# Two result lines per token, one scatter-add per expert block, and closing statistics on ScalarE

**Trace summary.** How to read it: one execution, slowest core, us unless ns; L and a number is a source line. 1 busy time by engine, 2 the same in 40 slices (tenths; PEclk the granted TensorE clock), 3 DMA queues, 4 the chain that set the end, 5 groups by cost and what they waited for, 6 DMA issues and landing times.

```text
span 1877.0 us, 33114 instructions
## 1 busy us (share of the span) xinstructions
PE 1775.9 (95%) x7478; PEld 1247.1 (66%) x7479; DVE 1126.2 (60%) x1653; ACT 763.3 (41%) x1043; POOL 726.1 (39%) x753
## 2 busy tenths in 40 slices
PE   6999999998889999899999999999999999999966
PEld 1546454446754465478887888888888878888823
DVE  4751766403868644657628898563965784555428
ACT  0210111222230021356638788563865774655400
POOL 2000000004822224635545565554654554555513
PEclk9999999999999999999999999999999999999978
DMA  9752000011343323668648899673987897678794
GB/s 381 268 207 91 1 0 0 0 36 40 113 164 147 144 112 88 195 237 331 241 157 323 313 361 370 236 262 99 359 271 236 278 356 214 189 223 253 221 321 190
DMA packets 113533, 376.76 MB, mean 201 GB/s; under 512 B 34858, under 2 KB 35018, under 8 KB 102739
## 3 DMA queue, kind: packets, MB, share of 16 engines
q1 hardware_dynamic: 65696, 298.45, 41.8%
q0 software_dynamic: 46640, 73.57, 15.3%
q10 hardware_dynamic: 1156, 4.21, 0.6%
HBM read 349.31 MB, written 130.40 MB: 256 GB/s over the span
## 4 chain that ended last, share of the span: by engine, by line
PE 78%; DMA 6%; DVE 5%; issue 3%; ACT 2%; POOL 2%; SPq 1%; DVEq 1%; ACTq 1%; POOLq 0%
PE psum L1286 9%; PE psum L1288 8%; PE psum L1287 8%; PE psum L1029 7%; PE psum L1134 5%; PE psum L1273 4%; PE psum L1307 4%; PE psum L1305 4%; PE psum L1306 4%; PE psum L1038 4%; DMA raw_weights<-in_w_gu 4%; PE psum L1347 3%; PE psum L987 3%; PE psum L1069 3%; PE psum L1188 2%
## 5 line engine op out<-in xcount | busy, mean ns | idle before, releaser
L1796 DVE TENSOR_TENSOR split_weights<-raw_weights,split_weights (+1 forms) x366 | 428.1, 1220 | 34.0 <-ACT split_weights L692 32.2
L692 ACT ACTIVATE split_weights<-raw_weights (+1 forms) x366 | 364.2, 1062 | 21.0 <-SPq L491 12.1
L1286 PE MATMUL psum<-split_weights,split_rows 128*128 (+1 forms) x832 | 334.9, 402 | 0.6 <-DVE split_rows L1785 0.6
L1288 PE MATMUL psum<-split_weights,split_rows 128*128 (+1 forms) x832 | 325.5, 391 | 0.0
L1287 PE MATMUL psum<-split_weights,split_rows 128*128 (+1 forms) x832 | 324.1, 390 | 0.0
L692 ACT ACTIVATE arena<-psum 128x1024 f32<-128x1024 f32 (+4 forms) x200 | 161.3, 811 | 397.6 <-PE psum L1029 107.1
L655 POOL DMA_INDIRECT pair_rows<-arena,idxs x104 | 200.2, 1925 | 35.1 <-issue 31.7
L692 ACT ACTIVATE split_rows<-psum 128x256 fp32r<-128x256 f32 (+1 forms) x209 | 148.4, 710 | 153.4 <-PE psum L1294 150.7
L1288 PEld LDWEIGHTS psum<-split_weights,split_rows 128*128 128x128 f32 x832 | 156.2, 188 | 34.6
L1286 PEld LDWEIGHTS psum<-split_weights,split_rows 128*128 128x128 f32 x832 | 156.9, 189 | 29.6 <-DVE split_rows L1785 0.8
L1287 PEld LDWEIGHTS psum<-split_weights,split_rows 128*128 128x128 f32 x832 | 156.8, 188 | 29.8
(11 more groups left out here) (261 smaller groups left out, 2453.7 us busy)
## 6 DMA issues: line engine op xcount, KB each, us to landing
raw_weights<-in_w_gu SPq DMA_DIRECT2D x62, 2048.0 KB, 11.0
raw_weights<-in_w_dn SPq DMA_DIRECT2D x62, 1024.0 KB, 9.3
arena<-in_w_ada SPq DMA_DIRECT2D x12, 2048.0 KB, 8.8
arena<-pair_rows SPq DMA_DIRECT2D x16, 1024.0 KB, 11.1
arena<-in_toks SPq DMA_DIRECT2D x18, 512.0 KB, 9.8
arena<-job_rows SPq DMA_DIRECT2D x16, 512.0 KB, 3.7
arena<-in_w_vog SPq DMA_DIRECT2D x1, 4160.0 KB, 12.7
arena<-in_w_qk SPq DMA_DIRECT2D x1, 4096.0 KB, 17.8
```

Of the source, the lines that this page charges most:

```text
L692: return act.activation(o, i, ACT.Copy)
L1286: mm(bank(3 + p), xk, part(par, 0, 512 * k), start=(k == 0), stop=False)
L1288: ins = mm(bank(3 + p), xl, part(par, 0, 512 * k), start=False, stop=(k == 7))
L1796: tt(cols(wsplit, (1 - par) * (2 * WE) + (WE + 1024 * c), 1024), cols(raw, (1 - par) * WE + 1024 * c, 1024), high, ALU.subtract).then_inc( ...
```

**Old kernel.**

| what | value |
| --- | --- |
| time, median of 3 runs | 1880.53 us (1880.15 to 1880.54) |
| the profiled execution: its time, its span | 1878.81 us, 1877.0 us |
| busy share of PE, DVE, ACT, POOL | 95%, 60%, 41%, 39% |
| PE busy from 1000 to 1300 us (DMA share 0.81) | 297.14 us |
| PE busy from 1780 to 1804 us (DMA share 0.80) | 5.43 us |
| granted clock from 1804 to 1815 us, from 1815 to 1863 us | 0.71, 1.00 |
| last eviction ends | 1788.48 us |
| last store of pair rows issued, last add issued, landed | 1789.73, 1794.15, 1799.56 us |
| first matmul of the closing sum | 1804.65 us |
| last VectorE pass ends | 1872.30 us |

**Computes.**

```python
_, idx = lax.top_k(scores + router_bias, 8)             # 8 of 64 experts for each token
...
yb = lax.map(expert_block, (xb, block_e)).reshape(n_rows, d)
routed = jax.ops.segment_sum(yb * row_w[:, None], row_tok, num_segments=n_tok)
shared = (jax.nn.silu(sg) * su) @ w_shared_down
y = (routed + shared).reshape(bsz, n, d)
return layer_norm_affine(DEEPNORM_ALPHA * stream + gate * y, ln_g, ln_b)
```

**Patch.**

`pair_rows` with four lines per token becomes two tensors with one line per token each, for blocks of even and of odd number. The first starts as the shared expert's result and the second as zeros, which are written in the front of the kernel from a tile that is zeroed there. Each block is added to its tensor by one indirect DMA with addition. The DMAs that added the shared result to the residual go, and so does the scaling of the shared weights. The block's scatter is issued after the gather in place of before it. At the end two lines per token are summed, and ScalarE makes the sum and the sum of squares that VectorE made before; the output stores move from ScalarE's queue to SP's.

```diff
+            sp.wait_ge(S("cbuf_zero"), 1)
+            sp.dma_start(y_dram[1].rearrange("(t p) n -> p t n", p=P), at(D0, 1024).unsqueeze(1).to_broadcast([P, NTX, D])).then_inc(S("zero_out"), 16)
...
-                sp.dma_start(shared_dram[P * j:P * j + P, :], yB[:, j % 2, :]).then_inc(S(f"acc_out{j % 2}"), 16)
+                sp.dma_start(y_dram[0][P * j:P * j + P, :], yB[:, j % 2, :]).then_inc(S(f"acc_out{j % 2}"), 16)
...
-            for j in range(3):
-                add_shared(j)
...
             for q in range(64):
-                if q in (24, 40, 62):
-                    add_shared(3 + (24, 40, 62).index(q))
...
-            def scatter(b, p, nth):
+            def add_rows(b, p, nth):
 
                 pool.wait_ge(S("m_y"), b + 2)
-                pool.tensor_copy(idxs[:, 2 * p:2 * p + 2].unsqueeze(2), idxS[:, :].rearrange("p (v n) -> p v n", v=2)[:, :, bass.ds(b, 1)]).then_inc(S("idx_copied"), 1)
+                pool.tensor_copy(idxs[:, p:p + 1], idxT[:, bass.ds(b, 1)]).then_inc(S("idx_copied"), 1)
                 pool.wait_ge(S("idx_copied"), nth)
                 pool.sem_inc(S("passed"), 1)
-                pool.indirect_dma_start(out=y_dram[0:NSUM, :], out_offset=bass.IndirectOffsetOnAxis(ap=idxs[:, 2 * p:2 * p + 1], axis=0),
-                                        in_=yB[:, p], in_offset=None, bounds_check=NSUM - 1, oob_is_err=False).then_inc(S(f"stored{p}"), 16)
-
-            def add_rows(p, before):
-
-                pool.wait_ge(S(f"stored{1 - p}"), before)
-                pool.sem_inc(S("passed"), 1)
-                pool.indirect_dma_start(out=y_dram[0:NSUM, :], out_offset=bass.IndirectOffsetOnAxis(ap=idxs[:, 2 * p + 1:2 * p + 2], axis=0),
-                                        in_=yB[:, p], in_offset=None, bounds_check=NSUM - 1, oob_is_err=False, compute_op=ALU.add).then_inc(S(f"added{p}"), 16)
+                pool.indirect_dma_start(out=y_dram[p][:, :], out_offset=bass.IndirectOffsetOnAxis(ap=idxs[:, p:p + 1], axis=0),
+                                        in_=yB[:, p], in_offset=None, bounds_check=SEQ - 1, oob_is_err=False, compute_op=ALU.add).then_inc(S(f"added{p}"), 16)
...
-                    scatter(2 * i + p, p, 4 * i + (2 * p + 6))
                     pool.wait_ge(S("m_xb"), 2 * i + (p + 4))
-                    gather(bass.ds(2 * i + (p + 5), 1), 1 - p, 4 * i + (2 * p + 7))
-                    add_rows(p, 16 * i + (16 + 16 * p))
+                    gather(bass.ds(2 * i + (p + 5), 1), 1 - p, 4 * i + (2 * p + 6))
+                    add_rows(2 * i + p, p, 4 * i + (2 * p + 7))
...
             def y_evac(b, p):
                 act.wait_ge(S("block_done"), b + 2)
-                act.wait_ge(S(f"stored{p}"), 8 * (b - p) + 16)
                 act.wait_ge(S(f"added{p}"), 8 * (b - p) + 16)
                 copy(yB[:, p], psY).then_inc(S("m_y"), 1)
...
-                act.wait_ge(S("out_ready"), j + 1)
-                act.dma_start(out[P * j:P * j + P, :], yres[j]).then_inc(S("out_done"), 16)
+                act.wait_ge(S("y_ready"), j + 1)
+                act.activation(squares[j % 2], yres[j], ACT.Copy, accum_out=ysum[:, j:j + 1]).then_inc(S("y_step"), 1)
+                act.wait_ge(S("y_step"), 2 * j + 1)
+                act.activation(ymean[:, j:j + 1], ysum[:, j:j + 1], ACT.Copy, scale=-1.0 / D).then_inc(S("y_step"), 1)
+                act.wait_ge(S("y_step"), 2 * j + 2)
+                act.activation(squares[j % 2], yres[j], ACT.Square, bias=ymean[:, j:j + 1], accum_out=yvar[:, j:j + 1]).then_inc(S("y_mv"), 1)
...
+                pe.wait_ge(S(f"y_in{j}"), 32)
+                for half, src in enumerate((yres[j], yodd[j])):
                     for h in range(2):
                         o = psum[:, (0 if j % 2 == 0 else 1536) + 512 * h:(512 if j % 2 == 0 else 2048) + 512 * h]
-                        ins = mm(o, ident, ybuf[HALF * (j % 4) + k][:, 512 * h:512 * h + 512], start=(k == 0), stop=(k == HALF - 1))
+                        ins = mm(o, ident, src[:, 512 * h:512 * h + 512], start=(half == 0), stop=(half == 1))
...
-                link(stt(y, x1_in[j], ALPHA, y, ALU.mult, ALU.add))
-                moments(y, mv[:, 2 * j:2 * j + 2], "y_mv", hst[:, 8:20] if j % 2 else stats)
+                stt(y, x1_in[j], ALPHA, y, ALU.mult, ALU.add).then_inc(S("y_ready"), 1)
                 if j >= 1:
                     finish(j - 1)
```

More of the change, by code:

```diff
@@ L35 @@
 DE = 256
-NPAIR = SEQ * TOPK
-HALF = TOPK // 2
-NSUM = SEQ * HALF
 XW = D + NE
@@ L86, in constant_tiles @@
     c[:, C_HALF:C_HALF + 16] = -0.5
-    pair = TOPK * (p[:, None, None] + P * np.arange(8)[None, :, None]) + np.arange(TOPK)[None, None, :]
-    c[:, C_TOK:C_TOK + 64] = np.where(pair < NPAIR // 2, pair - NPAIR // 2, pair - NPAIR // 2 + 1).reshape(P, 64)
+    c[:, C_TOK:C_TOK + 64] = np.repeat(p[:, None] + P * np.arange(8)[None, :] + 1, TOPK, axis=1)
     c[:, C_P] = p
@@ L149, in build @@
         idxg = sb("idxg", 2, U32)
-        idxs = sb("idxs", 4, U32)
+        idxs = sb("idxs", 2, U32)
+        ysum, ymean, yvar = (sb(n_, NTX) for n_ in ("ysum", "ymean", "yvar"))
         zrow = sb("zrow", P, parts=RP)
@@ L256, in build @@
         mask_r = overlay("mask", C0 + 16384 + 2 * NOH * P + 2 * P, 512, F32R)
-        Ttmp = at(C0 + 16384, 256).rearrange("p (b n) -> p b n", b=2)
+        Ttmp = at(C0 + 16384, P)
         idxT = sb("idxT", P + 3, U32)
-        idxP = sb("idxP", P, U32)
-        idxS = sb("idxS", 2 * P, U32)
         tbl = sb("tbl", 2 * P + 2, I32, parts=1)
@@ L269, in build @@
         wsd = at(A0 + 6144, 2048).rearrange("p (k n) -> p k n", k=2)
-        g2S = at(C0 + 19008, 1024)
         wsplit = overlay("split_weights", A0, 4 * WE, F32R)
@@ L285, in build @@
         g2B, lg2, lb2 = (at(D0 - WE + i * 1024, 1024) for i in range(3))
-        ybuf = [at(A0 + 1024 * i, 1024) for i in range(4 * HALF)]
+        yodd = [at(A0 + 1024 * i, 1024) for i in range(8)]
+        squares = [at(A0 + 8192 + 1024 * i, 1024) for i in range(2)]
         yres = [at(A0 + 24576 + 1024 * i, 1024) for i in range(8)]
@@ L292, in build @@
         t_dram = nc.dram_tensor("t_rows", [SEQ, XW], F32, kind="Internal").ap()
-        shared_dram = nc.dram_tensor("shared_rows", [SEQ, D], F32, kind="Internal").ap()
-        y_dram = nc.dram_tensor("pair_rows", [NSUM + 2 * NBUF, D], F32, kind="Internal").ap()
-        pairs = y_dram[0:NSUM, :].rearrange("(t k) n -> t (k n)", k=HALF)
+        y_dram = [nc.dram_tensor(f"sum_rows{i}", [SEQ, D], F32, kind="Internal").ap() for i in range(2)]
+        spare = nc.dram_tensor("spare_rows", [NBUF, D], F32, kind="Internal").ap()
         grow = nc.dram_tensor("modulation_rows", [4, D], F32, kind="Internal").ap()
@@ L443, in _ @@
                     sp.dma_start(wsd, a["w_shared_down"].rearrange("(p k) n -> p k n", k=2)).then_inc(S("ws_in"), 16)
-                    sp.dma_start(g2S, grow[3:4, :].to_broadcast([P, D])).then_inc(S("g2_in"), 16)
                 if j >= 2:
@@ L505, in _ @@
             sp.dma_start(lb2, a["ln2_b"].to_broadcast([P, D])).then_inc(S("rows2_in"), 16)
-            sp.wait_ge(S("x1_sum"), 16 * (NTX - 2))
-            for j in range(NTX - 2):
+            for i in range(2):
+                sp.wait_ge(S(f"x1_out{i}"), 64)
+            for j in range(NTX):
                 sp.dma_start(x1_in[j], x1_dram[P * j:P * j + P, :]).then_inc(S("rows2_in"), 16)
-            sp.wait_ge(S("x1_late_sum"), 32)
-            for j in (NTX - 2, NTX - 1):
-                sp.dma_start(x1_in[j], x1_dram[P * j:P * j + P, :]).then_inc(S("x1_late_in"), 16)
             sp.wait_ge(S("experts_done"), 1)
[L513 to L517, removed]
-            for j in range(NTX):
-                load_pairs(j)
+            for j in range(NTX):
+                sp.dma_start(yres[j], y_dram[0][P * j:P * j + P, :]).then_inc(S(f"y_in{j}"), 16)
+                sp.dma_start(yodd[j], y_dram[1][P * j:P * j + P, :]).then_inc(S(f"y_in{j}"), 16)
+            for j in range(NTX):
+                sp.wait_ge(S("out_ready"), j + 1)
+                sp.dma_start(out[P * j:P * j + P, :], yres[j]).then_inc(S("out_done"), 16)
             sp.wait_ge(S("out_done"), 16 * NTX)
@@ L599, in _ @@
                 rstd_of((S("x1_mv"), j + 1), mvk[:, j % 2, 1:2], 2 + j % 2, "x1_rstd")
[L601 to L605, removed]
             pool.wait_ge(S("proj_done"), NTX)
             pool.memset(at(4 * WE, 2 * XW), 0.0).then_inc(S("prepared"), 1)
[L609 to L612, removed]
-            for j in range(3):
-                add_shared(j)
             for i in range(2):
-                pool.dma_start(y_dram[NSUM + i:NSUM + i + 1, :], cst[0:1, 0:D]).then_inc(S(f"stored{i}"), 16)
-                pool.dma_start(y_dram[NSUM + 2 + i:NSUM + 3 + i, :], cst[0:1, 0:D]).then_inc(S(f"added{i}"), 16)
+                pool.dma_start(spare[i:i + 1, :], cst[0:1, 0:D]).then_inc(S(f"added{i}"), 16)
             pool.wait_ge(S("route_step"), SLOTS_READY)
             for q in range(64):
-                if q in (24, 40, 62):
```

(61 more changed lines are left out.)

**Forecast.** TensorE was taken to bound the expert stage, with no gain there; 3.5 us from routing, 3.5 from the drain and 13.5 from the closing sum made 20.5 us gained, so 1860 us, range 1852 to 1870.

**Outcome.** Run time stayed within half a per cent, down by 0.41%.

| what | before | after |
| --- | --- | --- |
| time, median of 10 runs | 1880.76 us (1877.69 to 1883.19) | 1873.22 us (1865.79 to 1880.67) |
| profiled execution: time, span | 1878.81 us, 1877.0 us | 1865.79 us, 1863.6 us |

The ratio is 0.9959, with a 95% interval of 0.9943 to 0.9975: faster by 7.5 us, where 20.5 were forecast. The profiled execution after is the shortest of its ten, so its span shows more gain than the median.

The account below looks back on a forecast made before the run.

Parts of the forecast that it names:

- the expert stage: About 800 to 1780 us: TensorE sets the pace at about 9.35 us a block, scatters run beside it, no gain expected.
- whether an add lands before its buffer is needed: Expert blocks: an add of all rows lands in an estimated 9 us, before the eviction some 17 us later, nearly always.
- The rival in the prediction: Expert blocks: late adds stall evictions, TensorE loses 0.35 us in each of 104 blocks, 36 us, about 1896 us; slower 0.06.
- The closing sum: End of kernel: two lines per token halve TensorE's 58.0 us, VectorE then paces at some 5.5 us a tile; 13.5 us gained.
- The clock, named as a smaller risk: Closing sum: TensorE, idling between tiles, stays at the lower clock and the sum gains little; no size or own chance given.
- The drain: End of the expert stage: the last add starts 4.4 us earlier but carries twice the rows; 3.5 us gained.
- Routing: Before the experts: three shared adds between GpSimd's one-hots and three small VectorE steps go; 3.5 us gained.
- The zero fill: Front of the kernel: writing 4 MB of zeros should land before ScalarE first needs its source tile; no cost.

**Why the forecast had the direction right and the size wrong.**

**The step that failed: the expert stage was put down as no gain and no loss.** The prediction looked at one wait, whether an add lands before its buffer is needed, and there it was right: adds land in a median of 8.2 us against the 9 us estimated, and the eviction waited for one only once, 1.5 us. But an add costs DMA engine time too, and the weight loads need the same engines. With half of the routed rows stored and half added, a 4096-byte scatter packet held an engine for 282 ns in the mean; with all added, 399 ns; with all stored, 161 ns (medians of all added and all stored: 328 and 161 ns). So the queue of gathers and scatters rose from 25.8% to 30.5% of the engines with no more bytes, and where nearly every block has a new expert the weights came late: from 1010 to 1180 us a load of 2048 KB landed in a median of 13.3 us where it had taken 11.1. The expert stage went from 982.9 to 1004.0 us. Two thirds of the 21.1 us are TensorE waiting (12.7 us idle before, 26.5 us after). The rest, 7.3 us, are the same matmuls taking longer: the granted clock was 0.50 (1.2 GHz) in four stretches of the stage, 13.7 us in all, three of them after waits of 2.73 to 3.31 us, where before it was 1.00 throughout.

**The main cause, shown:** the addition of all rows. With the changed kernel's blocks stored and not added (which leaves the sums out), order and bytes the same, the stage was 982.2 us and the time 1852.2 us; with only every second block stored, 989.4 us and 1855.7 us. With the kernel before made to add in both scatters, its stage grew from 982.9 to 997.2 us and its time from 1877.8 to 1890.3 us. The Trainium skill, "Collectives: The Full Stack", section "The bandwidth ceiling: the fold count and why AG ≠ RS ≠ AR", says of the add in a ReduceScatter, a collective between cores, that it reads two sources through one ring and so moves data at about half the rate of a copy. The medians here, 328 against 161 ns, have the same ratio; no run here shows what an added packet reads. The Trainium skill, "DMA: Bandwidth & Descriptors", section "Issuing engines are not separate DMA queues", says that DMAs run on the same 16 engines and interleave, whichever engine started them. The trace agrees: from 1010 to 1180 us the weight load of 2048 KB, from SP's queue, takes 10.8 us in the median with all blocks of GpSimd's scatters stored and 13.3 us with all added.

**A second cause, shown, that the prediction passed over:** it noted that the scatter would be issued later, behind the gather, and gave it no price. On one chip the change took 1874.5 us, and 1864.2 us with the add ahead of the gather; the stage fell from 1004.4 to 992.5 us. The weight loads from 1010 to 1180 us landed in about the same median in both, 12.9 and 12.8 us, so how the order acts stays open. The two causes overlap: the add ahead of the gather gives back 11.9 us of the stage, every second block stored 14.6 us, together more than the 21.1 lost. Taking both away in one kernel was not tried.

**The rival in the prediction** named the place, adds under the weight loads, but not the way: it had evictions stall, in every block; in truth splits of weights were late in about a dozen steps, and the loss (21 us of the stage) was below its 36.

**The closing sum: right in mechanism, sized too low.** 13.5 us were forecast; first matmul to last VectorE pass went from 67.7 to 47.6 us, 20.1 us. VectorE became the limit as forecast, at 4.91 us a tile and not 5.5, which is 4.7 us in eight tiles. The latency through ScalarE and GpSimd was overestimated: it was 4.1 us for the first tile (1819.59 to 1823.65) and not 6, mostly because GpSimd's two steps took 0.30 and 0.55 us in the mean where they had taken 1.03 and 1.46. The rest is in the ends: the forecast's 54 us ran to the last store, the 67.7 us that it was held against only to the last VectorE pass. The clock, named as a smaller risk for this sum, did not stay low: 0.60 from 1806 to 1817 us, after TensorE had idled, then 1.00 and 0.97, though TensorE was busy only 12.27 of the 20 us from 1830 to 1850.

**The drain: sized too low.** 3.5 us were forecast; last matmul of the experts to first matmul of the sum went from 17.2 to 10.7 us, 6.5 us. The add was issued sooner, as forecast, but it was not slower: the last one landed in 3.30 us, with all rows, where the one before took 5.41 us with half. The residual rows, which before were still waiting for the shared adds and were loaded beside it, had been loaded by then; no run tried this alone.

**Routing: half shown.** 3.5 us were forecast for the shared adds that GpSimd no longer issues between its one-hots, and for three small steps of VectorE. First to last one-hot matmul took 37.0 to 37.2 us in six executions with the changed routing, 39.7 and 39.6 us in the two with the old one: 2.5 us. But the stage began anywhere from 791.9 to 797.8 us in the executions with the changed routing and at 799.2 and 792.8 us with the old one, so what reaches the expert stage can't be told from the spread of the earlier stages.

**The zero fill: right.** The 4 MB of zeros written in the front were forecast to hold nothing up. The fill ran from 117.5 to about 130 us, and TensorE was busy 46.72 us of the 50 from 100 to 150 us in both traces.

In sum, in the profiled executions 26.6 us were gained in the drain and the closing sum and 7.3 by an earlier start of the expert stage, and 21.1 were lost in it; of the 13 us left, the median of ten runs shows 7.5. That the direction came out right is in part luck: the 20.5 us forecast would not have covered the 21.1 lost, had the drain and the closing sum not brought 9.6 us more than forecast.

**What to carry to other kernels.**

A DMA that adds in DRAM should be priced as engine time on all queues, not only by whether it lands in time for its own buffer: an added row cost twice a stored one here. Before trading a store and an add for one full add, look for stretches where the DMA share is near 1 and ask who else waits there. If a scatter must add, try it at the earliest point: 10 us hung on whether it went ahead of or behind the gather. And count what a wait does to TensorE's clock: some 5 of the 21 us lost in the stage were matmuls that ran longer after the waits.

**What was not expected.**

- GpSimd's small steps on 128 numbers took 301 and 553 ns in the mean in the closing stage after, 1025 and 1456 ns before, on the same shapes, though the first of them does one multiplication more after; other VectorE passes ran beside them. The cause was not isolated.
- Storing everything (19.2% of the engines for gathers and scatters, scatter behind the gather) gives the stage the same length as half stored with the store first (25.8%): 982.2 and 982.9 us. The share alone does not set the length: 992.5 us at 29.3% with the add first, 1004.4 us at 30.4% with it last, but 997.2 us at 31.5% in the kernel before with both scatters adding.
- The changed kernel's times spread over 14.9 us in ten runs (1865.79 to 1880.67), those of before over 5.5 us; on another chip they spread over 12.9 us in nine runs and 10.1 us in 14, and with the add first over 5.5 us in five.
